# The second layer's sliding-window and memory attention, taken in pairs of jobs

## The diff under test

The 64 jobs become 32 pairs (two heads of one tile). Both jobs of a pair are done in each visit of an engine; the score rows are scaled by the reciprocal sum before they are transposed; the values are the stationary operand, so that the result comes out already transposed, both heads in one bank; it is split at once into `mixed_high` and `XL`. The transposition of `mixed` is gone, and the first product with `w_out` takes three of its tiles inside the last steps. Scores have four banks, turned scores one, results one. The four quarters of a weight unit's split stand at consecutive places, where they stood at every second one, and the beside work of ScalarE and VectorE lags by 1 and 1 steps, where it was 2 and 3.

```diff
-    SLIDE_ORDER = staggered(16 + len(SWA), (0, 2, 3, 5))
-    EARLY_BLOCKS, LATE_BLOCKS, LATE_STEP = (0, 1, 2, 3, 6, 7), (4, 5), 15
-    SLIDE_PE = [[(stage, i) for stage, i in step if stage or i % 2 == 0] for step in SLIDE_ORDER]
-    def slide_name(i):
-        return ("mem", 1, i) if i < 16 else ("swa", i - 16)
+    PAIRS = 8 + len(SWA) // 2
+    TURN_LAG, VALUE_LAG, PART_LAG = 2, 3, 4
+    SLIDE_STEPS = PAIRS + PART_LAG
+    EARLY_BLOCKS, LATE_BLOCKS, LATE_STEP = (0, 1, 2, 3, 6, 7), (4, 5), 8
...
-    QUARTERS = {1 + 2 * q: q for q in range(4)}
+    QUARTERS = {1 + q: q for q in range(4)}
     for e, (layer, unit, k) in enumerate(BESIDE):
         if k == (FEATURE_STEPS if unit < 2 else VALUE_STEPS) - 1:
             for q in range(4):
-                QUARTERS[e + 1 + 2 * q] = q
-    BESIDE_LAGS = 2, 3
+                QUARTERS[e + 1 + q] = q
+    BESIDE_LAGS = 1, 1
     BESIDE_ENTRIES = max(QUARTERS) + 1
     def beside(n, lag=0):
-        steps, n = len(SLIDE_ORDER) - BESIDE_LAGS[1], n - lag
+        steps, n = PAIRS + 1, n - lag
         return range(BESIDE_ENTRIES * n // steps, BESIDE_ENTRIES * (n + 1) // steps) if 0 <= n < steps else []
...
-        for n, step in enumerate(SLIDE_PE):
+        for n in range(SLIDE_STEPS):
             if n == LATE_STEP:
                 PE.wait_ge(*after("rotated", ("q", 1)))
-                turn_all_pe("qT", q_tok, LATE_BLOCKS, "six")
+                turn_all_pe("qT", q_tok, LATE_BLOCKS, "scores")
+            step = [(stage, n - lag) for stage, lag in ((1, TURN_LAG), (0, 0), (2, VALUE_LAG)) if 0 <= n - lag < PAIRS]
             other = beside(n)
             for stream, k in woven(len(step), len(other)):
                 if stream == 1:
                     beside_pe(other[k])
                     continue
-                stage, i = step[k]
+                stage, p = step[k]
                 if stage == 0:
-                    slide_scores_pe(i)
-                    slide_scores_pe(i + 1)
-                elif i < 16:
-                    memory_job_pe(stage, i, i, 1, None, "six")
-                elif stage == 2:
-                    PE.wait_ge(*after("swa_recip", i - 16))
-                    turn_scores_pe(("swa", i - 16), S_of(i, SEQ, 1), band(SWA[i - 16][0]), "six")
-                elif stage == 3:
-                    t, h = SWA[i - 16]
-                    PE.wait_ge(*after("emptied", "turn", "swa", i - 16))
-                    ps = take_bank("six", "swa_out", i - 16)
-                    n_keys = band(t) // P
-                    for c in range(n_keys):
-                        mm = pe.matmul(ps[:, 0:HD], T_of(i, SEQ, 1)[:, c * P:(c + 1) * P],
-                                       kv_tok[:, t - n_keys + 1 + c, 256 + h // 3 * HD:256 + (h // 3 + 1) * HD],
-                                       start=c == 0, stop=c == n_keys - 1)
-                    mm.then_inc(*T.mark("full", "swa_out", i - 16))
+                    slide_scores_pe(2 * p)
+                    slide_scores_pe(2 * p + 1)
+                elif stage == 1:
+                    slide_turn_pe(p)
+                else:
+                    slide_values_pe(p)
+            if n >= PAIRS and n < PAIRS + 3:
+                out_tile_pe(n - PAIRS, 0)
+    def slide_width(p):
+        return MEM if p < 8 else band(SWA[2 * p - 16][0])
+    def slide_scores_of(i):
+        w = slide_width(i // 2)
+        return S_buf[i // 2 % 4][:, w * (i % 2):w * (i % 2) + w]
+    def slide_value(i, c):
+        if i < 16:
+            h = MEM_JOBS[i][1]
+            return mem_kv1[1][:, 1, c, h * HD:(h + 1) * HD]
+        t, h = SWA[i - 16]
+        return kv_tok[:, t - band(t) // P + 1 + c, 256 + h // 3 * HD:256 + (h // 3 + 1) * HD]
+    def pair_place(p):
+        t, h = MEM_JOBS[2 * p] if p < 8 else SWA[2 * p - 16]
+        return (6 if p < 8 else 0) + h // 2, slice(t * P, (t + 1) * P)
+    def last_pair(t):
+        return 8 + SH // 2 * (t + 1) - 1
+    def slide_turn_pe(p):
+        PE.wait_ge(*after("slide_scaled", p))
+        ps = take_bank("turned", "slide_turn", p)
+        for c in range(2 * slide_width(p) // P):
+            mm = pe.transpose(ps[:, c * P:(c + 1) * P], S_buf[p % 4][:, c * P:(c + 1) * P], ident)
+        mm.then_inc(*T.mark("full", "slide_turn", p))
+    def slide_values_pe(p):
+        PE.wait_ge(*after("emptied", "slide_turn", p))
+        ps = take_bank("sums", "slide_out", p)
+        n = slide_width(p) // P
+        for c in range(n):
+            for i in range(2):
+                mm = pe.matmul(ps[HD * i:HD * i + HD, 0:P], slide_value(2 * p + i, c),
+                               T_buf[p % 4][:, (n * i + c) * P:(n * i + c + 1) * P], start=c == 0, stop=c == n - 1)
+                if c == n - 1:
+                    mm.then_inc(*(T.mark("full", "slide_out", p) if i else T.mark()))
...
+    def slide_turn_act(p):
+        w = 2 * slide_width(p)
+        ACT.wait_ge(*after("full", "slide_turn", p))
+        act.activation(T_buf[p % 4][:, 0:w], bank_of("slide_turn", p)[:, 0:w], AF.Copy).then_inc(
+            *A.mark("emptied", "slide_turn", p))
+    def slide_high_act(p):
+        kb, tt = pair_place(p)
+        ACT.wait_ge(*after("full", "slide_out", p))
+        act.activation(mixed_high[:, kb, tt], bank_of("slide_out", p)[:, 0:P], AF.Copy).then_inc(
+            *A.mark("high", "slide_out", p))
+    def slide_exp_act(p):
+        ACT.wait_ge(*after("slide_max", p))
+        if p < 8 and p >= 4:
+            ACT.wait_ge(*after("full", "slide_turn", p - 4))
+        for i in range(2 * p, 2 * p + 2):
+            S = slide_scores_of(i)
+            if p < 8:
+                act.activation(S, bank_of("mem", 1, i)[:, 0:MEM], AF.Exp, bias=stat(1, i), scale=HD ** -0.5,
+                               accum_out=stat(2, i)).then_inc(*A.mark("emptied", "mem", 1, i))
+            else:
+                act.activation(S, S, AF.Exp, bias=stat(1, i), accum_out=stat(2, i)).then_inc(*A.mark())
+        if p >= 8:
+            act.activation(stat_pair(3, p), stat_pair(3, p), AF.Exp).then_inc(*A.mark("slide_exp", p))
     def sliding_act():
         turn_all_act("qT", EARLY_BLOCKS[4:], qT)
-        for n, step in enumerate(SLIDE_ORDER):
+        for n in range(SLIDE_STEPS + BESIDE_LAGS[1]):
             if n == LATE_STEP:
                 turn_all_act("qT", LATE_BLOCKS, qT)
-            for stage, i in step:
-                if i < 16:
-                    memory_job_act(stage, i, i, 1, ("turn", *slide_name(i - 4)) if i >= 4 else ())
-                    continue
-                t, h = SWA[i - 16]
-                w = band(t)
-                if stage == 0:
-                    ACT.wait_ge(*after("swa_max", i - 16))
-                    act.activation(S_of(i, w, 1), S_of(i, w, 1), AF.Exp, bias=stat(1, i), accum_out=stat(2, i)).then_inc(*A.mark())
-                    act.activation(stat(3, i), small_rows[:, 8 + h:9 + h], AF.Exp, bias=stat(1, i)).then_inc(
-                        *A.mark("swa_exp", i - 16))
-                elif stage == 2:
-                    turn_scores_act(("swa", i - 16), T_of(i, w, 1), w)
+            if 0 <= n - PART_LAG < PAIRS:
+                slide_high_act(n - PART_LAG)
+            if 0 <= n - TURN_LAG < PAIRS:
+                slide_turn_act(n - TURN_LAG)
+            if n < PAIRS:
+                slide_exp_act(n)
             for other in beside(n, BESIDE_LAGS[0]):
                 beside_act(other)
+    def slide_max_dve(p):
+        for i in range(2 * p, 2 * p + 2):
+            if p < 8:
+                DVE.wait_ge(*after("full", "mem", 1, i))
+                dve.tensor_reduce(stat(0, i), bank_of("mem", 1, i)[:, 0:MEM], AX.X, ALU.max).then_inc(*V.mark())
+                continue
+            t, h = SWA[i - 16]
+            w = band(t)
+            DVE.wait_ge(*after("full", "swa", i - 16))
+            DVE.wait_ge(*after("full", "slide_turn", p - 4))
+            dve.tensor_tensor_reduce(slide_scores_of(i), bank_of("swa", i - 16)[:, 0:w], const[:, K_SWA + 256 - w:K_SWA + 256],
+                                     HD ** -0.5, small_rows[:, 8 + h:9 + h], ALU.add, ALU.max,
+                                     stat(0, i)).then_inc(*V.mark("emptied", "swa", i - 16))
+        DVE.wait_ge(*V.so_far())
+        dve.tensor_scalar(stat_pair(1, p), stat_pair(0, p), -HD ** -0.5 if p < 8 else -1.0, None, ALU.mult).then_inc(
+            *(V.mark("slide_max", p) if p < 8 else V.mark()))
+        if p >= 8:
+            h = SWA[2 * p - 16][1]
+            dve.tensor_tensor(stat_pair(3, p), small_rows[:, 8 + h:10 + h], stat_pair(0, p), ALU.subtract).then_inc(
+                *V.mark("slide_max", p))
+    def slide_scaled_dve(p):
+        if p < 8:
+            DVE.wait_ge(*after("emptied", "mem", 1, 2 * p + 1))
+        else:
+            DVE.wait_ge(*after("slide_exp", p))
+            dve.tensor_tensor(stat_pair(2, p), stat_pair(2, p), stat_pair(3, p), ALU.add).then_inc(*V.mark())
+            DVE.wait_ge(*V.so_far())
```

(100 more changed lines are left out.)

## The computation

```python
s = jnp.einsum('bnqhgd,bnkhd->bnhgqk', qb, kband).astype(jnp.float32) * (dh ** -0.5)
s = jnp.where(valid[None, :, None, None, :, :], s, -jnp.inf)
m = jnp.maximum(jnp.max(s, axis=-1, keepdims=True), sink)
p = jnp.exp(s - m)
p = p / (jnp.sum(p, axis=-1, keepdims=True) + jnp.exp(sink - m))
o = jnp.einsum('bnhgqk,bnkhd->bnqhgd', p.astype(v.dtype), vband)
...
s = jnp.einsum('bqhd,bmhd->bhqm', mq, mk).astype(jnp.float32) * (dh ** -0.5)
p = jax.nn.softmax(s, axis=-1)
o = jnp.einsum('bhqm,bmhd->bqhd', p.astype(mv.dtype), mv)
...
mix = jnp.concatenate([main, mo], axis=-1) @ w_out[l]
x = x + rmsnorm(mix, g_mix_post[l])
```

## Where the time went without the edit

| | us |
|---|---|
| median of 3 runs (2084.36 to 2091.42) | 2088.64 |
| the profiled execution, by its own time | 2088.26 |
| its span in the profile | 2086.8 |
| TensorE busy | 2007.4 (96%) |
| VectorE busy | 1177.3 (56%) |
| ScalarE busy | 930.1 (45%) |

### One profiled run, no edit

The page is one execution under the profiler, slowest core; times in us unless marked ns, Lnnn a source line. Parts: engine busy times, 40 slices in busy tenths (PEclk is TensorE's granted clock), DMA queues, the critical chain, the costliest instruction groups (busy, mean ns, idle before and its releaser), DMA issues.

```text
span 2086.8 us, 25455 instructions
## 1 busy us (share of the span) xinstructions
PE 2007.4 (96%) x10032; PEld 1665.2 (80%) x10032; DVE 1177.3 (56%) x2609; ACT 930.1 (45%) x1926; POOL 241.9 (12%) x194
## 2 busy tenths in 40 slices
PE   7999999999999999999999999999999999999998
PEld 7987788887887777788887888878767887877786
DVE  4526454443226677464344226998976628867744
ACT  5547454433124477454343223367744233256630
POOL 1001010000001000000000002576730300000001
PEclk9999999999999999999999999999999999999999
DMA  5420122232233222222222233222232222210131
GB/s 204 154 98 25 61 92 91 92 101 101 84 118 114 78 90 84 91 91 101 101 101 90 92 108 115 81 81 81 81 101 91 101 84 81 99 41 21 41 121 61
DMA packets 28935, 190.07 MB, mean 91 GB/s; under 512 B 3392, under 2 KB 3664, under 8 KB 7568
## 3 DMA queue, kind: packets, MB, share of 16 engines
q1 hardware_dynamic: 25696, 175.98, 24.6%
q0 software_dynamic: 2544, 10.37, 1.5%
q10 hardware_dynamic: 576, 2.10, 0.3%
HBM read 184.24 MB, written 4.19 MB: 90 GB/s over the span
## 4 chain that ended last, share of the span: by engine, by line
PE 81%; DVE 11%; ACT 6%; issue 1%; POOL 0%; DMA 0%; SPq 0%; ACTq 0%; DVEq 0%; POOLq 0%
PE bank L432 24%; PE bank L434 23%; PE bank L433 23%; DVE bank L2234 5%; PE bank L1907 2%; PE bank L1895 1%; PE bank L588 1%; ACT WH L375 1%; PE bank L1286 1%; DVE WL L399 1%; PE bank L1900 1%; PE bank L1794 1%; PE bank L1271 1%; PE bank L1384 1%; PE bank L1810 1%
## 5 line engine op out<-in xcount | busy, mean ns | idle before, releaser
L432 PE MATMUL bank<-XH,WH 128*128 128x512 f32 (+2 forms) x1504 | 587.2, 390 | 11.9 <-DVE XL L604 6.1
L434 PE MATMUL bank<-XH,WL 128*128 128x512 f32 (+2 forms) x1504 | 559.7, 372 | 0.0
L433 PE MATMUL bank<-XL,WH 128*128 128x512 f32 (+2 forms) x1504 | 559.2, 372 | 0.0
L432 PEld LDWEIGHTS bank<-XH,WH 128*128 128x128 f32 (+1 forms) x1504 | 281.6, 187 | 72.9 <-issue 14.2
L433 PEld LDWEIGHTS bank<-XL,WH 128*128 128x128 f32 (+1 forms) x1504 | 281.8, 187 | 53.0 <-issue 6.0
L434 PEld LDWEIGHTS bank<-XH,WL 128*128 128x128 f32 (+1 forms) x1504 | 281.5, 187 | 50.1
L404 DVE TENSOR_TENSOR WL<-RAW,WH 128x2048 fp32r<-128x2048 f32 x59 | 135.2, 2292 | 297.5 <-ACT WH L378 297.4
L378 ACT ACTIVATE WH<-RAW 128x2048 fp32r<-128x2048 f32 x81 | 154.8, 1911 | 279.4 <-PE bank L434 279.4
L399 DVE SCALAR_TENSOR_TENSOR WL<-RAW,cols,WH 128x256 fp32r<-128x256 f32 (+2 forms) x456 | 201.7, 514 | 82.8 <-ACT WH L375 82.7
L375 ACT ACTIVATE WH<-RAW,cols 128x256 fp32r<-128x256 f32 (+2 forms) x456 | 200.9, 523 | 46.3 <-PE bank L434 38.8
L2234 DVE SCALAR_TENSOR_TENSOR bank<-conv_in,cols,bank 128x512 f32<-128x512 f32 x290 | 198.3, 754 | 1.1
(11 more groups left out here) (323 smaller groups left out, 3113.1 us busy)
## 6 DMA issues: line engine op xcount, KB each, us to landing
RAW<-weights SPq DMA_DIRECT2D x164, 1024.0 KB, 4.8
row_a<-rows POOLq DMA_DIRECT2D x6, 512.0 KB, 6.2
x_res<-x SPq DMA_DIRECT2D x4, 512.0 KB, 10.8
kv<-mem_park POOLq DMA_DIRECT2D x2, 1024.0 KB, 5.2
out<-x_res ACTq DMA_DIRECT2D x4, 512.0 KB, 2.6
mem_tok<-mem SPq DMA_DIRECT2D x1, 1024.0 KB, 8.5
mem_tok<-mem POOLq DMA_DIRECT2D x1, 1024.0 KB, 5.2
mem_park<-m_keys POOLq DMA_DIRECT2D x2, 512.0 KB, 2.9
```

What stands on the lines that cost most here:

```text
L432: pe.matmul(ps, ah, bh, start=first, stop=False)
L433: pe.matmul(ps, ah, bl, start=False, stop=False)
L434: return pe.matmul(ps, al, bh, start=False, stop=last)
```

## Measured

Slower: a run takes 1.3% more time than it did.

The kernel takes 2116.18 us after the change (median of 4 runs, 2113.11 to 2118.87), against 2088.01 us before (4 runs, the three of the table ahead and one more). The ratio is 1.0131, with a 95% interval of 1.0113 to 1.0148: 28 us, or 1.3%, slower. The time lies within the range that was forecast.

The account below looks back on a forecast made before the run. It took a VectorE-ScalarE loop of waits to bound the attention stage: 119 us for pairs, 22 quarters, 9 rotations and copies, 12 drain, so remaining output tiles start 33 us later; 2121 us, range 2095 to 2146.

Parts of the forecast that it names:

- a closed loop of waits between VectorE and ScalarE: Attention steps: one step can't overlap the next, VectorE idle during ScalarE's exponentials; about 119 us for 32 pairs.
- a wide pair: Attention loop: one step of a wide pair takes 4.3 us, from exponentials, maxima, high and low parts, scalings and handovers.
- the quarters of the weight split: Attention loop: quarters on ScalarE and VectorE, less overlap, add 2.8 us for each of 8 units, 22 us.
- The prediction's rival: Attention stage: TensorE stays the bound, softmax stays hidden, kernel ends at 2080 us; faster by over 0.3% had chance 0.11.
- the steps of 32 pairs: Attention stage: wide, narrow and memory pairs together take about 119 us.
- rotations and copies: Attention stage: rotations and key copies add 9 us to the steps.
- the drain: End of the attention stage: the drain with its three output tiles adds 12 us.
- Narrow pairs: Attention loop: a step of a narrow pair takes some 3.6 us.
- memory pairs: Attention loop: a step of a memory pair takes 3 us.
- the transposition's 6 us: Attention path: dropping the transposition of `mixed` saves 4.5 us of TensorE, about 6 us on the path with its waits.
- The first scores: Start of the attention stage: first scores at about 730 us; remaining output tiles then start near 892 us, 33 us later.
- TensorE's work for a pair hardly grows: Attention steps: the change adds hardly any TensorE work per pair; what it adds is a loop of waits.

## Afterwards

### Why the prediction was right

The attention of the second layer was put into pairs of jobs, and the forecast was 2121 us, between 2095 and 2146, slower. The kernel took 2116.18 us against 2088.01.

**The main cause is a closed loop of waits between VectorE and ScalarE.** Each engine works through a step in a fixed order. VectorE's is low part, scaling of the pair before, maxima of the new pair, quarters; ScalarE's is high part, copy of the turned scores, exponentials of the new pair, quarters. The scaling needs the exponentials made just before, the exponentials need the new maxima, the low part needs the high part of the same step, which ScalarE makes only after the exponentials before it. So nothing of a step overlaps the next: 3.7 us for a wide pair, 5.9 us with three quarters in it. The prediction had this loop, with VectorE idle while ScalarE makes its exponentials, and this is what the rows of the kernel after show (VectorE stands for 1.41 us, then ScalarE for 1.87 us). With the same pairs and the stages of scaling, turn, values, high part, low part and VectorE's beside work each at least one step later, and a second results bank in place of the fourth for scores, the kernel took 2087.63 us, 0.9985 (0.9971 to 0.9998) of the kernel before. The 28 us are the price of the short distances, that of VectorE's beside work among them, and not of the pairs.

**Half of it is VectorE's part of the split of the weights.** The prediction had 22 us for the quarters of the weight split in the loop. With VectorE's beside work one step later and nothing else changed, the kernel took 2102.12 us, 14 us less (ratio 1.0067 instead of 1.0131). ScalarE's own quarters stay in the loop in that run. Whether the quarters are crowded or spread makes no difference: with every second place again it took 2114.16 us.

**The prediction's rival, that TensorE stays the bound,** would have ended at 2080 us. The chain of waits says otherwise. Its summary over the stage, from 740 to 840 us before and from 740 to 865 us after (share of the chain by engine, operation and line):

```profile
by line: PE bank L1794 14.6%; PE bank L432 13.6%; PE bank L1810 12.9%; PE bank L433 11.4%; PE bank L434 11.4%; PE bank L1286 9.9%; PE bank L1384 5.2%; DVE WL L425 4.3%; DVE S L1845 2.8%; ACT S L1826 2.6%; PE bank L1375 2.2%; ACT WH L413 1.6
```
```profile
by line: ACT S L1857 18.6%; DVE WL L429 14.4%; DVE S L1886 13.3%; DVE S L1908 12.2%; ACT WH L417 5.5%; DVE XL L1913 5.4%; DVE small L1890 3.7%; DVE small L1904 3.3%; issue 3.0%; ACT S L1854 2.8%; DVE small L1880 2.2%; ACT mixed_high L1844 1
```

Before, the chain runs over TensorE's products; after, over the exponentials, the quarters, the maxima and the scaling.

**The sum, term by term.** The prediction reckoned 162 us from the first scores to the remaining output tiles: 119 for the steps of 32 pairs, 22 for quarters, 9 for rotations and copies, 12 for the drain. Measured were 159.5 us. That it came so close is in part luck, as its errors offset each other: up to the last sink exponential it had 150 us and 141.7 were measured, and behind it 12 us and 17.8 were measured.
- A wide pair was put at 4.3 us and took 3.70. From start to start in the step from 848.98 to 852.68 us of the kernel after, the exponentials with the sink took 1.10 us (reckoned 1.3), the high and low part 0.49 (0.52), the sum, reciprocal and scalings 0.92 (0.8), the maxima up to the next exponential 1.19 (1.36); the 0.3 us for handovers came nowhere on top. The sink was put at 0.28 us, its length in the kernel before; it now takes 0.19, and the next instruction starts 0.09 us behind its start. Narrow pairs without other work took 3.08 us (3.6), memory pairs 2.78 (3).
- By its own prices the 32 pairs add up to 18 x 4.3 + 6 x 3.6 + 8 x 3 = 123 us, and not 119. By the measured ones they come to 18 x 3.70 + 6 x 3.08 + 8 x 2.78 = 107 us (an estimate).
- Four quarters were put at 2.8 us. In the one step of the pairs that has all four of a unit they added 2.75 us (6.93, against 4.18 in a wide step with the same copy of beside values and no quarter). The other units are spread over two steps: three added 2.16 us (5.86 - 3.70) and one added 0.95 (4.65 - 3.70), 3.1 together, and two and two as much. That makes about 25 us for the eight units (an estimate) where 22 were reckoned, and leaves about 10 us for rotations and copies, where it had 9.
- The drain was put at 12 us and took 17.8, since it has waits of its own. TensorE waits 2.2 us for a low part and 0.6 us for a copy of beside values, ScalarE 4.2 us for a turn that stands behind a whole output tile, and six output products, mostly at half clock, took 2.57 us where six take 1.4 us at full clock (an estimate from starts 0.23 us apart). So the transposition's 6 us came back as 3.3; with the stages one step further apart, it came back as 4.1.
- The start was mis-sized. The first scores were put at about 730 us; they stood at 724.7 in the kernel before. From there it needs 134.6 us and not 129, so that the 162 us make a loss of 27 us and not 33. The stage measured a loss of 24.9 us, and the span 28.3, since the rest of the execution was 3.4 us longer. That puts the measured time 5 us under the 2121 us.

**One sentence of it missed a gain, without harm:** that TensorE's work for a pair hardly grows. It shrank. With the values as the stationary operand the two heads of a pair go to two column halves, and the products of the window pairs, 168 instructions in both kernels, are busy for 15.9 us where they took 26.7 us. The groups by form, before and after:

```profile
L1794 PE MATMUL bank<-kv_tok,T 128*128 128x64 f32 x168 | 26.7, 276 | 1.3 <-ACT S L1826 0.8 <-ACT T L1291 0.3
```
```profile
L1816 PE MATMUL bank<-T,kv_tok 128*64 128x128 f32 x168 | 15.9, 308 | 16.2 <-DVE XL L1913 16.2
```

The Trainium skill describes this in "TensorEngine Tiling (Array Packing)", section "When to Use Tiling", as the swap of stationary and streaming operand with column tiling, for an operand of at most 64 columns; the trace agrees, with eight such products in 0.66 us, where four of the old form took 0.55 or 0.66 us. Nothing of this reached the time, as TensorE had left the chain. With the stages apart the stage was 4.5 us shorter than before the change, of which the drain has 4.1, and the kernel only 1.4 us faster.

**What stays open.** The run with the stages apart changed the distances, the banks and the beside work together. Two results banks alone did nothing (2114.20 us) and the beside work alone gave 14 us, so the other 14.5 us belong to the distances of the stages, with or without the second bank; the distances with one results bank were not run. Of the 4.5 us that the stage won with the distances, 4.1 were lost behind it in the profiled execution, where TensorE has the same products as before; whether that is more than scatter is not shown.

**The clock as a rival.** The granted clock of TensorE was 0.90 from 730 to 840 us of the kernel after, a mean of stretches at 0.5 and at 1.0 (its levels of 1.2 and 2.4 GHz), where it was 1.00 before. It was 0.97 with the stages apart and 0.97 with VectorE's beside work later. It is not what makes the steps long: the wide steps of 3.70 us lie in stretches at 1.00, and two steps with one quarter took 4.65 us at a mean of 0.73 and 4.66 at 1.00. In one wide step it did cost something:

```profile
803.79 0.51 ACT L1857 ACTIVATE S<-S,small 128x256 f32<-128x256 f32 x1 [2.55 <-DVE small L1894]
...
808.40 0.51 ACT L1857 ACTIVATE S<-S,small 128x256 f32<-128x256 f32 x1 [2.39 <-DVE small L1894]
```

This step has no quarter and took 4.61 us instead of 3.70. TensorE was busy throughout at 0.50 of its clock until 807.21, and VectorE waited 0.82 us for the scores, the only such wait among the window pairs. With the products of the drain that is about 2 us (an estimate). What the clock cost in the memory pairs was not isolated; one of their steps lies at 0.50 throughout.

### What to carry to other kernels

In a software pipeline over engines that each keep program order, write down for every step who waits for whom in the *same* step. If the arrows close (exponential to scaling to maximum to exponential), the step lasts as long as the sum of its parts, whatever the busy shares say; one more step of distance costs buffers and steps at the end, and here, given to every stage and to VectorE's beside work, it brought 28 us back. Check all rings before moving one stage: putting the maximum first opened one and closed another, and left the time where it was (ratio 1.0128 after 1.0131).

### What the runs showed of the hardware

- TensorE's clock fell in a stage in which it still was busy for 89.7 of 110 us. After a wait of 2.2 us for the low part, the granted clock was 0.50 from 865.4 to 868.8 us, the level of 1.2 GHz, and 512-column products start every 0.43 us; from 869.0 us on it was 1.00, 2.4 GHz, and they start every 0.23 us (start, length). A wait of 2.5 us that ended at 856.57 us was followed by no such stretch (1.00 from 855 to 860 us). The rows of the change of level:

```profile
867.47 0.63 PE L438 MATMUL bank<-WH,XL 128*128 128x512 f32 x1
...
867.90 0.63 PE L436 MATMUL bank<-WH,mixed_high 128*128 128x512 f32 x1
...
869.02 0.39 PE L436 MATMUL bank<-WH,mixed_high 128*128 128x512 f32 x1
...
869.25 0.40 PE L437 MATMUL bank<-WL,mixed_high 128*128 128x512 f32 x1
```

- A second bank did not help TensorE here, where it stood off the chain. The Trainium skill ("Perfetto Trace Analysis", section "Matmuls") advises that independent groups of products rotate through different banks. Here TensorE's wait for the results bank was 17.4 us in the stage after the change, and a second bank alone turned it into a wait for the scaled scores (16.9 us) and left the time where it was (2114.20 us, ratio 1.0124 after 1.0131). Whether the second bank is needed once the stages stand apart, no run shows.
